# Indexer scores in the projection stage, with rope turned by TensorE and the selection started with the first DeltaNet round

### What does this kernel compute?

```python
h = rms_norm(x, norm_mix_g[l])
qa, ka, va, qi, ki, wi, qb, kb, vb, zb, bb, ab = split(h @ w_in[l])
# A, for blocks of 128 queries: the lightning indexer, then attention over the chosen keys
rel = relu(einsum('bqhd,bsd->bqhs', rope(qi), rope(ki)))      # 8 heads of 64
iscore = einsum('bqhs,bqh->bqs', rel, wi)
iscore = where(key_pos < limit, iscore, -inf)
_, sel = lax.top_k(iscore, 256)
s = rope(qa) . rope(ka)[sel] * 64**-0.5;  p = softmax(s);  o_a = p @ va[sel]
# B: gated DeltaNet
q, k, v = split(silu(causal_depthwise_conv([qb, kb, vb], conv_w)))
q, k = l2_norm(q), l2_norm(k)
g = -exp(a_log) * softplus(ab + dt_bias);  beta = sigmoid(bb)
o_b = rms_norm(gated_delta_rule_chunked(q, k, v, g, beta), norm_g) * silu(zb)
x = x + concat(o_a, o_b) @ w_out[l]
x = x + square(relu(rms_norm(x, norm_ffn_g) @ w_ff1[l])) @ w_ff2[l]
return rms_norm(x, norm_final_g)
```

### Which lines change?

The indexer moves into the first stage. Its rows are taken from the projection's staging tile in SBUF and not from DRAM. TensorE multiplies them with two permutation matrices ("turns"), which gives the rows and the half-turned rows in PSUM; VectorE multiplies these with cos and sin and adds them, and ScalarE and VectorE split the sum into high and low parts. From a slot of the first stage on, the 64 score pieces are matched to the slots at 1.45 and then 2.2 pieces each, through three PSUM banks, and relu is written back into the same bank. Values and gates are made in the first stage too. The accumulators of the projection have 4 banks and not 5. For the first four blocks ScalarE scales x while it rounds it, and VectorE makes the low part from x; before, VectorE scaled x first and GpSimd made most low parts. In the second stage the probes begin in the middle of the first round, three for each engine in every round; the load of the first tile no longer follows the gates. Scores stay in SBUF between the stages.

```diff
+            slots = [first + 3 + g for g in range(4)] if i > self.NB else (end - 2, end - 2, end - 1, end - 1)
+            out += [(i, g) for g, at in enumerate(slots) if at == s]
...
+class IndexPlan:
...
+        self.units = []
+        for i, half in ((0, 0), (0, 1)):
+            self.add_unit("ik", i, half, self.small[0] + 2, 7 if half else 4)
+        for n, u in enumerate(self.queries):
+            for half in range(2):
+                self.add_unit("iq", 2 * n + half, half, u + 2, 7 if half else 4)
+        for i in range(1, tokens.NB):
+            for half in range(2):
+                self.add_unit("ik", i, half, self.small[i] + 2 + half, 7)
+        for i in range(tokens.NB):
+            self.put("sp", self.small[i - 1] + 2 if i else 1, "table", i)
+        self.pieces = [(o, 512 * b, h) for o in range(self.NO) for b in tokens.blocks[0:tokens.NB] for h in range(IDX_HEADS)]
+        first = [(1, x, 0) for (o, x, h) in self.pieces if o == 0 and h == 0]
+        self.pieces = first + [p for p in self.pieces if p not in first]
+        N, start, last_block = len(tokens.units), after + 5, tokens.x_first[-1]
+        room, n = 0.0, 0
+        for slot in range(start, N - 2):
+            room += 1.45 if slot < last_block else 2.2
+            while n < min(room, len(self.pieces)):
+                self.put("pe", slot, "scores", n)
+                self.put("act", slot + 1, "relu", n)
+                self.put("dve", slot + 1, "acc", n)
+                n += 1
...
+    def add_unit(self, what, n, half, slot, bank):
+        j = len(self.units)
+        self.units.append((what, n, half, bank))
+        for eng, at, step in (("pe", slot, "turn"), ("dve", slot + 1, "rope"), ("act", slot + 1, "round"), ("dve", slot + 1, "low")):
+            self.put(eng, at, step, j)
...
-    WR, RAW, SR, CR, BANKS = 4, 3, 4, 4, 5
+    WR, RAW, SR, CR, BANKS = 4, 3, 4, 4, 4
...
-        by_pool = lambda n: n % 3 != 2 if n >= 31 else n >= 1
+        by_pool = lambda n: n >= 1
...
+        side_bank = ps[:, 4, :]
+        score_bank = lambda n: ps[:, (4, 6, 7)[n % 3], 0:piece_w(n)]
...
+        low_by_dve = lambda i, g: i < NB
...
+            for k in range(2):
+                last = nc.vector.scalar_tensor_tensor(out=xl[:, at + k], in0=x_raw[:, g, k], scalar=gm[:, 2 * g + k:2 * g + k + 1],
+                                                      in1=xh[:, at + k].bitcast(fp32), op0=ALU.mult, op1=ALU.subtract)
+            last.then_inc(xl_dve, 1)
...
+                        nc.vector.tensor_tensor(rows, rope_bank(n, 0), rope_turn(n, 0), ALU.mult).then_inc(by_cos, 1)
+                        nc.vector.tensor_tensor(rope_bank(n, 1), rope_bank(n, 1), rope_turn(n, 1), ALU.mult).then_inc(by_sin, 1)
+                        dve.wait_ge(by_cos, n + 1)
+                        dve.wait_ge(by_sin, n + 1)
+                        nc.vector.tensor_tensor(rope_bank(n, 0), rope_bank(n, 1), rows, ALU.add).then_inc(roped, 1)
...
+                        dve.wait_ge(relu_done, n + 1)
+                        dve.wait_ge(bar_in, 16)
+                        dve.wait_ge(w_done, 1)
+                        if n:
+                            dve.wait_ge(score_added, n)
+                        nc.vector.scalar_tensor_tensor(out=to, in0=score_bank(n), scalar=w_idx[:, o, h:h + 1], in1=before,
+                                                       op0=ALU.mult, op1=ALU.add).then_inc(score_added, 1)
...
+                        last = nc.scalar.activation(xh[:, at + k], x_raw[:, g, k], ACT.Copy, scale=gm[:, 2 * g + k:2 * g + k + 1])
...
+                        act.wait_ge(scored, n + 1)
+                        nc.scalar.activation(score_bank(n), score_bank(n), ACT.Relu).then_inc(relu_done, 1)
...
+                        if index.before(n):
+                            pe.wait_ge(lowered, index.before(n)[-1] + 1)
+                        for k in range(2):
+                            last = nc.tensor.matmul(rope_bank(n, k), turns[rows, 2 * (rows.start // HD) + k, :], stage_of(u)[rows, at],
+                                                    start=True, stop=True)
+                        last.then_inc(turn_done, 1)
...
+                        pe.wait_ge(lowered, index.units_for(index.pieces[n]))
+                        if n < 3:
+                            pe.wait_ge(small_done, NB)
+                            pe.wait_ge(v_low, NB)
+                            pe.wait_ge(gate_act, 7)
+                            pe.wait_ge(lowered, len(index.units))
+                        else:
+                            pe.wait_ge(score_added, n - 2)
+                        nc.tensor.matmul(score_bank(n), iq_hi[:, o, h, :], ikeys[:, x:x + w], start=True, stop=False)
+                        nc.tensor.matmul(score_bank(n), iq_lo[:, o, h, :], ikeys[:, x:x + w], start=False, stop=True).then_inc(scored, 1)
...
-        self.for_scores = len(self.units)
-        self.units += [("aq", o, None) for o in reversed(range(self.NO))] + [("ak", g, h) for h in halves for g in range(KV_HEADS)]
+        self.units = [("aq", o, None) for o in reversed(range(self.NO))] + [("ak", g, h) for h in halves for g in range(KV_HEADS)]
...
-            slot = first_piece + 3 * n // 2
-            self.put("pe", slot, "scores", n)
-            self.put("act", slot + 1, "relu", n)
-            self.put("dve", slot + 2, "acc", n)
-            ends[o] = slot + 3
...
-            self.put("dve", next(slot for slot in range(ends[o], self.slots) if slot % STAGES == at("a0")), "begin", o)
-            start = ends[o] + STAGES if eng == "act" else scored
-            free = [slot for slot in range(start, self.slots) for place in places
-                    if slot % STAGES == at(place) and (slot >= scored or place == "m2")]
+            self.put("dve", o, "begin", o)
+            free = [slot for slot in range(STAGES // 2, self.slots) if slot % STAGES in map(at, places)]
```

More of the change, by code:

```diff
@@ new lines, in groups_at, with __init__, before, units_for @@
+        return out
+class IndexPlan:
+    def __init__(self, S, OWN, tokens):
+        self.NO, self.parts = OWN // P, {}
+        self.keys_of = lambda o: S - OWN + (o + 1) * P
+        chunk = lambda u: tokens.loads[tokens.units[u][0]][1]
+        self.small = [u for u in tokens.direct if chunk(u) == C_SMALL]
+        self.queries = [u for u in tokens.direct if C_QI <= chunk(u) < C_QI + 4]
+        self.values = [u for u in tokens.direct if chunk(u) == C_VA]
+        for i, u in enumerate(self.small):
+            self.put("pe", u + 2, "small", i)
+            self.put("act", u + 3, "small", i)
+        for i, u in enumerate(self.values):
+            self.put("pe", u + 2, "values", i)
+            self.put("act", u + 3, "values_hi", i)
+            self.put("dve", u + 3, "values_low", i)
+            self.put("sp", u + 4, "values_out", i)
+        self.put("sp", self.values[-1] - 1, "bar", 0)
+        after = self.small[-1] + 4
+        for eng, slot, k in (("dve", after, 0), ("act", after, 0), ("dve", after + 1, 1), ("pe", after + 1, 0), ("act", after + 2, 1),
+                             ("pe", after + 3, 1), ("dve", after + 3, 2), ("act", after + 4, 2), ("dve", after + 5, 3), ("sp", after + 5, 0)):
+            self.put(eng, slot, "gates", k)
+        self.units = []
[21 more added lines that the diff above has]
+                n += 1
+        assert n == len(self.pieces)
+        self.block_of = lambda piece: [512 * b for b in tokens.blocks].index(piece[1])
+    def add_unit(self, what, n, half, slot, bank):
[3 more added lines that the diff above has]
+            self.put(eng, at, step, j)
+    def before(self, j):
+        return [k for k in range(j) if self.units[k][3] == self.units[j][3]]
+    def units_for(self, piece):
+        i = self.block_of(piece)
+        return max(n for n, (what, k, _, _) in enumerate(self.units) if what == "iq" or k == i) + 1
+    def put(self, eng, slot, *step):
+        self.parts.setdefault((eng, slot), []).append(step)
+    def at(self, eng, slot):
+        return self.parts.get((eng, slot), [])
@@ L148, in norm_and_projection, with rope_turn, rope_to, like @@
         acc_of = lambda u: ps[:, u % BANKS, 0:width(u)]
-        spread = ps[:, 7, :]
+        spread = ps[:, 5, :]
         ss_bank = lambda i: ps[:, 5 + i % 2, :]
+        side_bank = ps[:, 4, :]
+        score_bank = lambda n: ps[:, (4, 6, 7)[n % 3], 0:piece_w(n)]
+        piece_w = lambda n: min(512, index.keys_of(index.pieces[n][0]) - index.pieces[n][1])
+        is_stored = lambda u: u not in index.small + index.queries + index.values
+        stores_before = lambda d: len([e for e in range(d % SR, min(d, len(plan.direct)), SR) if is_stored(plan.direct[e])])
+        stage_of = lambda u: stage[:, plan.direct_at[u] % SR, :]
+        flat = lambda t: t[:, :, :].rearrange("p a b -> p (a b)")
+        rope_bank = lambda j, k: ps[:, index.units[j][3], OWN * k:OWN * (k + 1)]
+        def rope_turn(j, k):
+            what, n, half, _ = index.units[j]
```

(99 more changed lines are left out.)

488 lines of the change are left out of this document (242 added, 246 removed).

### What does the profiler show before the change?

The page is one execution under the profiler, slowest core; times in us unless marked ns, Lnnn a source line. Parts: engine busy times, 40 slices in busy tenths (PEclk is TensorE's granted clock), DMA queues, the critical chain, the costliest instruction groups (busy, mean ns, idle before and its releaser), DMA issues. The chain is left out here.

```text
span 1196.7 us, 16851 instructions; the slowest of 8 cores (1169.3 to 1196.7 us)
## 1 busy us (share of the span) xinstructions
PE 959.5 (80%) x5853; PEld 828.3 (69%) x5853; DVE 755.4 (63%) x1258; ACT 619.1 (52%) x1048; POOL 535.3 (45%) x685
## 2 busy tenths in 40 slices
PE   4789999999992326878766877775788898999997
PEld 3667788787992214767665767664566688999996
DVE  4455374758441456676999997787688635545543
ACT  5434352535441215557778788722476645445443
POOL 2563745737430348656778766421010032444440
PEclk9888788889996558999899899887899999999999
DMA  5636556474763982224687532110500044555651
GB/s 163 215 118 182 176 160 190 119 215 127 187 149 84 200 224 57 57 57 104 149 217 188 129 90 79 43 38 2 209 19 1 1 143 137 191 181 171 190 190 51
DMA packets 128196, 155.69 MB, mean 130 GB/s; under 512 B 33152, under 2 KB 92000, under 8 KB 127072
## 3 DMA queue, kind: packets, MB, share of 16 engines
q1 hardware_dynamic: 121776, 144.64, 43.4%
q10 hardware_dynamic: 6336, 9.96, 3.0%
HBM read 129.38 MB, written 25.20 MB: 129 GB/s over the span
## 5 line engine op out<-in xcount | busy, mean ns | idle before, releaser
L469 PE MATMUL ps<-xh,wh 128*128 128x512 f32 (+1 forms) x480 | 189.8, 395 | 37.7 <-DVE xl L170 16.9
L1484 POOL TENSOR_TENSOR m_wl<-m_raw,m_wh 128x1024 fp32r<-128x1024 f32 x38 | 91.3, 2402 | 248.0 <-ACT m_wh L1641 248.0
L471 PE MATMUL ps<-xh,wl 128*128 128x512 f32 (+1 forms) x480 | 185.1, 386 | 0.0
L470 PE MATMUL ps<-xl,wh 128*128 128x512 f32 (+1 forms) x480 | 185.1, 386 | 0.0
L158 POOL TENSOR_TENSOR wl<-w_raw,wh 128x1024 fp32r<-128x1024 f32 x45 | 107.8, 2401 | 153.4 <-ACT wh L361 129.2
L469 PEld LDWEIGHTS ps<-xh,wh 128*128 128x128 f32 x480 | 98.1, 204 | 62.2 <-POOL wl L158 16.2
L305 DVE SCALAR_TENSOR_TENSOR conv_out<-ps,cw,conv_out 128x511 f32<-128x511 f32 (+3 forms) x108 | 77.6, 718 | 81.0 <-ACT conv_out L374 78.4
L470 PEld LDWEIGHTS ps<-xl,wh 128*128 128x128 f32 x480 | 98.5, 205 | 15.4 <-issue 1.0
L471 PEld LDWEIGHTS ps<-xh,wl 128*128 128x128 f32 x480 | 98.2, 205 | 15.8
L1581 PE MATMUL m_ps<-m_ah,m_wh 128*128 128x256 f32 x320 | 93.3, 292 | 3.8 <-DVE m_al L1820 3.0
L1641 ACT ACTIVATE m_wh<-m_raw 128x1024 fp32r<-128x1024 f32 x72 | 75.8, 1053 | 38.1 <-DMA m_raw<-w_units 38.0
(11 more groups left out here) (257 smaller groups left out, 2485.7 us busy)
## 6 DMA issues: line engine op xcount, KB each, us to landing
m_raw<-w_units SPq DMA_DIRECT2D x72, 512.0 KB, 4.0
w_raw<-w_proj SPq DMA_DIRECT2D x54, 512.0 KB, 5.3
x_raw<-xT SPq DMA_DIRECT2D x32, 512.0 KB, 7.0
projT<-conv_out ACTq DMA_DIRECT2D x32, 256.0 KB, 4.8
g_kv<-projT SPq DMA_DIRECT2D x32, 256.0 KB, 5.5
g_rot<-projT SPq DMA_DIRECT2D x41, 128.0 KB, 6.4
g_rot<-projT SPq DMA_DIRECT2D x20, 256.0 KB, 6.4
g_gb<-gates_dram SPq DMA_DIRECT2D x16, 256.0 KB, 5.2
```

The lines of the kernel that those rows point to most:

```text
L469: nc.tensor.matmul(acc, high[:, k, :], part(xh), start=(k == 0), stop=False)
L470: nc.tensor.matmul(acc, high[:, k, :], part(xl), start=False, stop=False)
L471: last = nc.tensor.matmul(acc, low[:, k, :], part(xh), start=False, stop=(k == KC - 1))
L1484: engine.tensor_tensor(wl[:, n % RING, :], raw[:, n % RAW, :], wh[:, n % RING, :].bitcast(fp32), ALU.subtract).then_inc(done, 1)
```

### How fast was the old version?

| | us |
|---|---|
| median of 3 runs | 1184.67 (1183.55 to 1198.36) |
| profiled execution | 1198.84, span of the slowest core 1196.7 |
| spans of the cores | 1169.3 to 1196.7, granted clock 0.893 to 0.920 |
| busy in the span: TensorE (PE) | 959.5 (80%) |
| VectorE (DVE) | 755.4 (63%) |
| ScalarE (ACT) | 619.1 (52%) |
| GpSimd (POOL) | 535.3 (45%) |

### What did the forecast say?

TensorE was taken to bound the first stage, with reloading and rotating rows, gates and then VectorE's probes limiting the DeltaNet stage. Terms +50 and -84 gave -34 us, shaded to 1156 us, range 1130 to 1188.

### What happened to the run time?

The changed kernel took 1144.16 us in the median of 4 runs (1135.12 to 1168.45), the kernel before 1186.88 us in the runs beside it. In the traces of the kernel before and of three of the experiments some cores have a granted clock of 0.81 for a part of the first stage; where that touches a number, it is said.

A forecast was written before the change was run, and what follows sets the result against it.

The forecast's parts named there:

- a shading: Whole kernel: the sum of -34 us taken a little smaller, for stalls in the fuller first stage, to 1156 us.
- The fill: Head of the DeltaNet stage, up to the second tile's distance step: without gates, rope units and values, 40 us saved.
- the 30 us: DeltaNet stage: the second distance step expected after about 30 us from the stage's start, where it came after 70 us.
- The fourteen rounds: DeltaNet stage after the second distance step: 14 rounds that took 307 us, 28 us saved.
- The price: DeltaNet rounds: about ten with probes at 20.6 us each, four without at some 18 us.
- The tail: Last 86 us of the DeltaNet stage: they lose the selection's end, 16 us saved.
- The score matmuls: First stage, on TensorE's path: 128 score matmuls of 512 columns at 0.26 us add some 33 us.
- Rope, transposes and gates: First stage, TensorE: 14 us for the rope's fp32 matmuls and 3 us for transposes and gates added.
- The 14 us for the rope's own matmuls: First stage, TensorE: the rope's 32 fp32 matmuls with 256 columns, estimated at 14 us.
- The waits for the low parts of x and w: First stage, waits for xl and wl: some go away, others may come with four banks; counted as nothing.
- The rival that every piece waits for VectorE: First stage: slots wait for VectorE's program order, stage grows by 95 us, time 1196 us; no separate chance given.

### Why was the prediction right, and which of its steps were not?

The forecast was 1156 us, 34 us less than before by the sum and a little less after a shading, range 1130 to 1188. Measured were 1144.16 us, 0.9603 of the time before. Time and direction lay inside, the gain of 47 us was larger than the sum. Part of that agreement is luck: two large terms of the first stage were off in opposite directions.

The main cause is that the rope rows of the indexer are no longer loaded and rotated at the head of the DeltaNet stage. From that stage's start to its third tile the kernel before took 88.9 us and the changed kernel 30.6, a gain of 58 us, larger than the whole measured one of 47. Of the 58, 46 lie behind the first tile. With four rope units of the same kind put back there, and nothing else, that part went from 24.0 back to 63.9 us (70.1 before) and the time was 1192.5 us, level with the kernel before (ratio 0.998). With their loads alone, 4 MB of rows and 2 MB of tables that nobody reads, it took 49.8 us and the time was 1167.8 us: of the 40 us, 26 come from the transfers, which stand in the one issuing queue before the tile's own round trip through DRAM, and the other 14 with the work on the rows, where GpSimd waits for tables in program order. The 12 us before the first tile, where the gates had stood, did not come back with these units; no run shows their cause.

- **The fill was put at 40 us, the distance from the stage's start to the second tile falling from 70 to 30 us.** The mechanism was right, the size was not. On the mean of the cores this distance went from 68.0 to 11.1 us, 57 less. The step that failed is the 30 us: it was set without a row. A tile's work begins with GpSimd's distance step; once no rotation stands before it, GpSimd comes from the first tile's to the second's in 5 us, and no wait for a transfer was left between them (4.6 us on core 6, against 52.2 on core 7 before).
- **The fourteen rounds, 28 us saved.** From the second tile's step to the last one's 305.0 us became 282.2, so 23 were saved. With the selection begun only at the seventh round the last thirteen of them took the same, 263.0 against 262.8 us. So the place of the probes is not what shortened them; by exclusion it is the score and rope work that left, but no run puts that back. The price was wrong too, 18 us for a round without probes and 20.6 for one with: the two rounds from the 13th to the 15th tile, with hardly a probe in the changed kernel, took 24 us each, since the selection's last steps now stand there, and 18.5 us with three probes each when the selection began late.
- **The tail, 16 us saved.** 12.9 were. With the selection begun at the seventh round the tail took 85.0 us and not 73.2: the early start is worth 12 us there, and about 10 in the whole time.
- **The score matmuls, 33 us at 0.26 us each.** Right. With one head of eight the first stage was 27.6 us shorter, 30.1 on the cores that the clock of 0.81 did not touch, 0.25 to 0.27 us for each of 112 matmuls. Work in program order on a TensorE that is the limit was paid in full here; relu and accumulation were hidden.
- **Rope, transposes and gates, 17 us.** This step failed. The kernel before with nothing but the new handling of x and w (ScalarE scales x as it rounds it, VectorE makes low parts of x, GpSimd nearly all low parts of w, some groups of x come earlier) has a first stage of 329.9 us, so all that the indexer's move adds costs 67 us, not 50. The scores explain 32 to 34 of them (128 matmuls at 0.25 to 0.27 us), 33 to 35 are the rest, twice the 17; four PSUM banks for the projection in place of five and the value rows are in it too, and no run parts them. The 14 us for the rope's own matmuls were right, 16 units at 0.9 us; what they set off was left out. Seven of the sixteen rope units, taken out, gave 18 to 20 us back, 2.6 to 2.9 each: their own 6 us, 6 to 9 us in which TensorE waits for VectorE's low part of the rotated query rows, and the rest, as an estimate, matmuls at a lower clock (0.77 and not 1.00 from 40 to 70 us on core 2). These units stand in the first 75 us, two a slot, and share two banks.
- **The waits for the low parts of x and w, "I count them as nothing".** This step failed too, to the other side, and hid the one before. The new handling of x and w alone made the first stage 32 us shorter and the kernel about 2% faster.
- **The rival that every piece waits for VectorE, and the stage grows by 95 us, did not come.** TensorE waited 3.9 us in all for accumulated scores.

Two errors of about 17 and 32 us in opposite directions made the first stage look better forecast than it was (+50, measured +35).

### What carries over to other kernels?

Price the head of a stage by what stands in each engine's and each DMA queue's program order before the first item that the stage's chain needs: here 6 MB that nobody read cost 26 us, since a small round trip was issued 23 us later behind them and took 8.2 us in place of 2.3. Work moved onto an engine that sets the pace was paid at its full rate, and a short chain between engines (multiply, rotate, round, take the low part) through two banks cost TensorE about three times its own share, by waits and by the lower clock that went with them. More units in flight, or the units further apart, would be the thing to try; no run here did. When a diff rewrites how a stage feeds its limiting engine, count that as a term of its own, from the idle time that the group list shows: 38 us stood there, and 32 of the stage's time went.

### What did the runs show of the hardware?

From 180 to 300 us of the changed kernel, where TensorE was busy without a gap, the granted clock is 1.00 on all eight cores, 2.4 GHz. In the fill, with TensorE busy for 9 of 21 us, the granted clock is 0.50, 1.2 GHz (core 6). Between lies a value that had not been expected: 0.81 for 40 us and more without a change, on cores 0, 1, 6 and 7 of the kernel before, on cores 2 and 3 of the kernel with the new handling of x and w, on cores 0 and 1 of the one with one head, and on cores 2 and 3 of the one with the late selection (there from 362 us on), while the other two cores of the same die had 0.92 to 0.99 on the mean of the same stretch. In the run with one head these two cores ended the first stage at 377 us and the other six at 367. The Trainium skill, page "TensorE: Matmul & The Clock Gate", Part 1, tells of a limiter that takes a whole die to 13/16 of the clock once three of its cores run dense matmuls. The value agrees, 13/16 being 0.81; that it takes the whole die does not agree with these traces, in which it held two cores of four.
